# Two-layer recurrent decoder step on one core: the first output product is split around the last head norms, the router's counts and running counts take separate banks, and conditioning products move

## The diff under test

It touches five places.

1. In `ab`, the first column group of the output product is cut in two. The part over the delta rule heads runs before the HGRN2 `head_norms`, into four banks of ACT's ring, the part over the HGRN2 heads after `head_outputs`. DVE reads these four banks in place of ACT.
2. In the routing, `cond_product` of the first group stands ahead of the wait for `CHOSEN`; the counts have a bank of their own, and the running counts another, which DVE reads after it has told SP the order.
3. In the first layer's routing, where four conditioning groups are made (the second layer's has two), the turns of the last two follow `gather(0)`.
4. ACT runs a one-column activation with the function that comes next (`table_of`) ahead of the router's sigmoid, and another with the square root after the experts.
5. After the last pass, DVE finishes x tile by tile, where it did so in two halves of four tiles.

```diff
+                pe.wait_ge(gdn_heads_ready, 1)
...
+                banks = [bank_for_act() for _ in range(4)]
+                def output_of_heads(first):
+                    w = next_slot().rearrange("p (k n) -> p k n", n=BANK)
+                    for mt, b in enumerate(banks):
+                        for kk in range(first, first + HEADS):
+                            mm = pe.matmul(b[:, 0:T], w[:, kk - first, mt * P:(mt + 1) * P], h[:, kk * T:(kk + 1) * T],
+                                           start=(kk == 0), stop=(kk == DK - 1))
...
+                output_of_heads(0).then_inc(weights_used, 1)
                 pe.wait_ge(norms_ready, 2)
                 head_norms(NRH, range(HEADS))
+                from_dve()
+                output_of_heads(HEADS)
+                slot_read(act_full)
...
+                groups = COND_ROUTE[layer] + COND_RANK[layer]
+                cond_product()
                 from_dve()
                 b = bank_for_dve()
                 for c, (at, k_) in enumerate(tiles):
-                    pe.matmul(b[:, 0:E], ones[0:k_, :], CHOSEN[0:k_, c * E:(c + 1) * E], start=(c == 0), stop=(c == TILES - 1))
-                upto = b[:, E:E + TILES * E]
+                    mm = pe.matmul(b[:, 0:E], ones[0:k_, :], CHOSEN[0:k_, c * E:(c + 1) * E], start=(c == 0), stop=(c == TILES - 1))
+                mm.then_inc(dve_full, 1)
+                upto = bank_for_dve()[:, 0:TILES * E]
...
-                conditioning(COND_ROUTE[layer] + COND_RANK[layer])
+                cond_product()
+                cond_turn()
+                cond_turn()
+                for _ in groups[2:]:
+                    cond_product()
...
                 gather(0)
+                for _ in groups[2:]:
+                    cond_turn()
...
-                    from_dve()
-                    projections(h, DK, 2, bank_for_dve, dve_full)
+                    projections(h, DK, 1, bank_for_dve, dve_full)
...
+            def table_of(func):
+                act.activation(table[:, :], eps, func)
...
+                table_of(ACT.Sigmoid)
                 experts(layer)
+                table_of(ACT.Sqrt)
...
-                cp(count, b[:, 0:E])
                 stt(key, b[:, 0:E], float(E), MK("tie"), ALU.mult, ALU.add)
-                freed(cp(upto, b[:, E:E + TILES * E]))
+                freed(cp(count, b[:, 0:E]))
...
                 done(cp(by_rank[0:1, :], rank[0:1]), order_ready)
+                b = bank()
+                freed(cp(upto, b[:, 0:TILES * E]))
...
-                for half_ in range(2):
-                    outputs(half_).then_inc(x_ready, 4)
-                    n.up(x_ready, 4)
+                for kk in range(DK):
+                    b = bank()
+                    xk = x[:, kk * T:(kk + 1) * T]
+                    stt(xk[:, 0:PROMPT], b[:, 0:PROMPT], modv[:, 40 + kk, 0:1], xk[:, 0:PROMPT], ALU.mult, ALU.add)
+                    of_samples = TMP[:, kk * C:(kk + 1) * C]
+                    freed(tt(v3(of_samples, SEQS), v3(b[:, PROMPT:T], SEQS), spread(modv[:, 40 + kk, 1:MODS], 2, SEQ_LEN), ALU.mult))
+                    tt(xk[:, PROMPT:T], xk[:, PROMPT:T], of_samples, ALU.add).then_inc(x_ready, 1)
+                n.up(x_ready, DK)
```

More of the change, by code:

```diff
@@ L209, in trunk_program @@
         rs = sb("rs", T)
+        table = sb("table", 1)
         overflow = ctx.enter_context(nc.sbuf_tensor("overflow", [1, 2], mybir.dt.int32))
@@ L2527, in _ @@
                 for kk in range(DK):
-                    b = bank()
-                    residual(b, kk, 16, freed).then_inc(x_ready, 1)
+                    if layer == 0 and kk < 4:
+                        i = N_OUTPUT_BANK + kk
+                        residual(bank_of_act(i), kk, 16, lambda ins: freed_of_act(ins, i)).then_inc(x_ready, 1)
+                    else:
+                        residual(bank(), kk, 16, freed).then_inc(x_ready, 1)
                     dve.wait_ge(x_ready, n.up(x_ready))
```

14 lines of the change are left out of this document (added).

## What the kernel has to compute

```
for layer in 0, 1:
    mod = silu(c) @ w_ada[layer] + b_ada[layer]          # per sequence: shift, scale, gate, twice
    h = rmsnorm(x) * (1 + scale) + shift
    layer 0: o_a = gated delta rule heads (4),  o_a = rmsnorm(o_a) * gdn_norm * silu(z)
             o_b = HGRN2 heads (4),             o_b = rmsnorm(o_b) * hgrn_norm * silu(hgate)
             out = concat(o_a, o_b) @ ab_w_out
    layer 1: out = Mamba-2 SSD mixer(h) @ ssd_w_out
    x = x + gate * out
    h = rmsnorm(x) * (1 + scale') + shift'
    scores = sigmoid(h @ router_w); 2 experts of 16 per token, both in one of 4 groups
    x = x + gate' * sum over the chosen experts of weight * (silu(h @ w_gate) * (h @ w_up)) @ w_down
y = rmsnorm(x)
```

## The kernel as it stood

| | |
|---|---|
| median of 3 runs | 1359.41 us |
| profiled execution | 1358.92 us |
| its span, first to last instruction | 1357.0 us |
| around the span | 1.92 us |
| mean granted TensorE clock | 0.973 |
| PE busy / DVE / ACT / POOL | 92% / 42% / 21% / 4% of the span |

### One profiled run, no edit

The page is one execution under the profiler, slowest core; times in us unless marked ns, Lnnn a source line. Parts: engine busy times, 40 slices in busy tenths (PEclk is TensorE's granted clock), DMA queues, the critical chain, the costliest instruction groups (busy, mean ns, idle before and its releaser), DMA issues.

```text
span 1357.0 us, 19563 instructions
## 1 busy us (share of the span) xinstructions
PE 1242.3 (92%) x7954; PEld 720.1 (53%) x7954; DVE 570.7 (42%) x1302; ACT 282.6 (21%) x530; POOL 52.9 (4%) x43
## 2 busy tenths in 40 slices
PE   5988999998989999999799999999998789999995
PEld 2565777764644444444366655556565434444442
DVE  1534663545261223322544565787402612233224
ACT  2333223220131000000133231344100310000001
POOL 0000000000000000000000021332000000000000
PEclk9999999997989999999999999999999899999998
DMA  9503213479649999998642243344713399999970
GB/s 389 246 0 125 82 63 125 147 305 361 266 160 419 418 418 419 420 417 331 261 163 84 84 153 126 118 153 186 279 51 122 149 418 419 418 419 419 420 314 40
DMA packets 53135, 336.14 MB, mean 248 GB/s; under 512 B 5185, under 2 KB 5697, under 8 KB 15537
## 3 DMA queue, kind: packets, MB, share of 16 engines
q1 hardware_dynamic: 51664, 323.45, 59.3%
q0 software_dynamic: 1376, 11.36, 2.2%
HBM read 318.83 MB, written 15.96 MB: 247 GB/s over the span
## 4 chain that ended last, share of the span: by engine, by line
PE 81%; DVE 8%; DMA 3%; issue 3%; ACT 2%; POOL 2%; SPq 1%; DVEq 0%; ACTq 0%; PEldq 0%
PE bank L1308 24%; PE bank L698 22%; PE bank L1275 5%; PE bank L1229 5%; PE bank L1343 5%; PE bank L718 3%; PE bank L778 2%; DMA pool<-w_ada_in 2%; DMA pool<-moe_w_up_in 1%; DVE pool L2338 1%; POOL pool L643 1%; PE bank L1150 1%; PE bank L749 1%; DVE x L2446 1%; PE bank L1167 1%
## 5 line engine op out<-in xcount | busy, mean ns | idle before, releaser
L698 PE MATMUL bank<-h,pool 128*128 128x320 f32 x1280 | 365.8, 443 | 10.6 <-ACT pool L1563 3.3
L1308 PE MATMUL bank<-pool 128*32 128x512 f32 (+1 forms) x2304 | 341.0, 594 | 15.0 <-PE bank L1308 6.5
L698 PEld LDWEIGHTS bank<-h,pool 128*128 128x128 f32 x1280 | 243.4, 193 | 126.1 <-issue 26.7
L1308 PEld LDWEIGHTS bank<-pool 128*32 128x32 f32 (+1 forms) x2304 | 106.8, 118 | 229.3 <-issue 215.1
L1343 PE MATMUL bank<-pool 128*128 128x320 f32 x256 | 76.1, 441 | 9.2 <-PE bank L1308 6.7
L1275 PE MATMUL bank<-pool 128*128 128x128 f32 (+1 forms) x768 | 77.3, 278 | 0.8 <-issue 0.8
L1275 PEld LDWEIGHTS bank<-pool 128*128 128x128 f32 (+1 forms) x768 | 74.0, 190 | 3.0 <-issue 1.0
L2446 DVE SCALAR_TENSOR_TENSOR x<-bank,mod,x 128x256 f32<-128x256 f32 x64 | 30.7, 479 | 103.8 <-PE bank L1343 103.8
L2446 DVE SCALAR_TENSOR_TENSOR x<-bank,pool,x 128x256 f32<-128x256 f32 x64 | 30.7, 479 | 103.7 <-PE bank L1343 103.7
L1343 PEld LDWEIGHTS bank<-pool 128*128 128x128 f32 x256 | 46.2, 189 | 50.7 <-issue 30.9
L1229 PE MATMUL bank<-pool 128*128 128x320 f32 x256 | 69.3, 433 | 0.3 <-PE bank L1229 0.3
(11 more groups left out here) (405 smaller groups left out, 1202.8 us busy)
## 6 DMA issues: line engine op xcount, KB each, us to landing
pool<-moe_w_gate_in SPq DMA_DIRECT2D x64, 1024.0 KB, 16.7
pool<-moe_w_up_in SPq DMA_DIRECT2D x64, 1024.0 KB, 17.8
pool<-moe_w_down_in SPq DMA_DIRECT2D x64, 1024.0 KB, 14.3
pool<-w_ada_in SPq DMA_DIRECT2D x48, 1024.0 KB, 8.6
pool<-ssd_w_in_in SPq DMA_DIRECT2D x20, 1024.0 KB, 7.9
pool<-ab_w_in_in SPq DMA_DIRECT2D x16, 1024.0 KB, 22.5
pool<-ssd_state_in SPq DMA_DIRECT2D x4, 2048.0 KB, 10.3
ssd_s_out<-pool SPq DMA_DIRECT2D x4, 2048.0 KB, 9.3
```

The lines of the kernel that those rows point to most:

```text
L698: mm = pe.matmul(b[:, 0:T], ws[kk // 4][:, kk % 4, mt * P:(mt + 1) * P], rhs[:, kk * T:(kk + 1) * T], start=(kk == 0), stop=(kk == nk - 1))
L1308: mm = pe.matmul(b[at:at + w_, :], lhs(kk0 + kk)[:, at:at + w_], ws[e][:, o_:o_ + BANK], start=(first and kk == 0), stop=(last and kk == p ...
```

## Timing with the edit

New time over old: 0.9931, so faster.

The changed kernel took 1351.74 us (median of 6 runs, 1350.95 to 1354.41), the kernel before beside it 1362.18 (6 runs, 1359.11 to 1364.81). The ratio is 0.9931, 95% interval 0.9915 to 0.9947, or 9.4 us. The kernel before has its highest median in the first set, 1362.18; in the later sets it is 1358.76 to 1361.24, so 9.4 us is rather on the high side. The profiled execution has a span of 1349.1 us, 7.9 less than before, at a mean clock of 0.977.

A forecast was written before the change was run, and what follows sets the result against it. PE work was taken as the bound (81% of the span), so only waits could go: 2.7 + 3.4 + 2.4 + 0.8 + 0.4 = 9.7 us off 1358.92 gave 1349.2, median 1349.7, range 1344.5 to 1356.5.

The forecast's parts named there:

- The split output product: First mixer's output product: delta rule half starts before the head norms; 2.7 us gained, bounds 5.1 and -3.6.
- The rival with the whole second half at the lower clock: Split product's second half runs at the lower clock throughout: -3.6 in place of 2.7, 1356.0 us; chance 0.06.
- the loads behind `mixer_done`: SP's routing constants and eight conditioning blocks, told 6 us later; the second column group hides them, otherwise up to 6 us.
- The counts: Routing: DVE ranks 2.3 us sooner in the first layer and 2.4 in the second; lower bound, nothing gained.
- The cover: PE's 2.22 us wait for DVE's choice of experts hides the 1.93 us conditioning product; gone if that takes 3.64.
- The prediction's sign for this step: In the changed profile, DVE's first ranking step 2.3 us after its choice of experts is told, where it is 3.6.
- Pass 0: Expert weights land earlier: first layer gains 3.4 us (bounds 1.3 and 5.8), held by loads; second layer gains 2.4.
- The step for the two turns: First layer's routing: two turns, 1.3 us, stay ahead of the gather, the last two go behind; gather 5.8 us earlier.
- Tables: Sigmoid's 1.28 us table load moves into ACT's 1.29 us wait in the routing; nothing gained or lost.
- the rival by it: ACT held up behind the new table load by another 1.28 us in each layer: 2.6 us less, 1352.3; chance 0.05.
- The end of the experts: Norm sum after the last pass ends 0.8 us sooner; in the first layer half is counted, 0.4 us.
- The step "tile by tile": After the last pass DVE takes 0.79 us a tile, eight ending at 1343.6; norm sum at 1344.7 against 1345.54.

The follow-up runs named there:

- the second set: The changed kernel timed once more, unchanged, against the kernel before: ratio 0.9941 (0.9921 to 0.9961), 8.0 us.
- one_bank: The changed kernel with counts and running counts in one bank again, read by DVE together ahead of the ranking: ratio 0.9950 to the kernel before.
- only_end: The kernel before with x finished tile by tile after the last pass, nothing else of the change: ratio 0.9999.
- only_split: The kernel before with the split output product alone: ratio 0.9982, 2.4 us.
- two_ahead: The changed kernel with two conditioning products ahead of the counts in place of one: ratio 0.9963 to the kernel before.

## Looking back

### Why the prediction was right

It gave 1349.7 us for the median and the kernel took 1351.74; against the kernel before beside it, it gave 9.7 us less and 9.4 came, 8.0 in the second set. The split and the earlier loads of pass 0 made nearly all of the gain, as it said; that the sum came so close is in part luck. By its own steps:

- **The split output product**, 2.7 us: 3.3 in this profile, 2.5 as a mean over all. First half, head norms and DVE's steps came as worked out. (DVE waited 5.98 us for the head norms; "some 5" was a slip, as the prediction's own times give 6: 327.37 + 0.82 against 322.13.) The clock cost the second half 1.8 us, where 2.36 was taken; over the ten profiles that half took 10.30 to 11.59 us, 1.5 to 2.8 more than at the upper clock. The rival with the whole second half at the lower clock did not come. That the loads behind `mixer_done` are hidden held too: the stretch to DVE's choice stayed at 38.45 us (38.53 before).
- **The counts**, ranking 2.3 and 2.4 us sooner: 2.06 and 2.26 behind the choice. The cover was there, but what made the ranking early was the running counts' own bank (1.1 us, `one_bank`) and the upper clock under the counts (0.91 us in place of 1.26, and the running counts behind them alike), not the product ahead. In the first layer the clock's share, some 1.1 us, hangs on the profile that one compares with: the old routing ranked 3.90 us behind the choice, 3.65 in `only_end` and 2.77 in `only_split`, where the clock was at the upper level; with the new routing the counts took 0.91 to 0.94 us in all eleven profiles. The prediction's sign for this step, a ranking 2.3 us after the choice is told, does not follow from its sum, which takes 2.3 off 3.6 and leaves 1.3; 1.6 came.
- **Pass 0**, 3.4 and 2.4 us: 3.05, and 2.37 from the norm sum on. That the loads and not PE hold the first layer was right, shown by the waits of 1.66 and 1.33 us and by `two_ahead` and `one_bank`. The size of the 3.05 holds the same 1.1 us; against `only_split` it is 1.9. The step for the two turns (1.3 us each way) missed the 3.3 us that they would have waited for DVE.
- **Tables**, nothing gained or lost: this held for ACT's waits. The copy stood 0.14 us late, and the sigmoid, which had started 0.24 us behind the strip sums (379.87 to 380.11), came right behind them; the choice moved by -0.08 and -0.14 us. Whether it holds for the whole is open: in the three profiles of the new routing without the sigmoid's table ahead, the second layer lost 1.0 us against the kernel before in place of gaining 2.4. The step looked at ACT's waits, and not at the clock at which PE runs beside them; the sum for the second layer took the transposes at 2.84 us, and in those three profiles they took 5.4. The Trainium skill, "ScalarE: Activation LUTs", section "What ACT_TABLE_LOAD costs", has another 1380 ns of drain for each switch; the rival by it did not come, since ACT paused on neither side of the load (the scaling ahead of it ended at 377.23, the load ran 377.25 + 1.28, the activation started at 378.54).
- **The end of the experts**, 0.8 and 0.4 us: 0.22 and 0.23 at the norm sum. The step "tile by tile" followed DVE alone to the last square and one last product. The other seven products were taken as done by then, but PE comes to the norm sum only behind the combine, 4.68 us, and needs 4.32 us for it; before, PE had stood idle for just 0.2 us of that. In the first layer PE's wait behind the norm sum took 5.57 us before (667.38 to 672.95, with one matmul in it) and 5.90 after, so nothing is left of the 0.23 in these two profiles. In the other twelve it took 5.15 to 5.66 us, with the old finish and with the new, so neither the 0.4 us nor a loss is shown; why PE waits is not shown either.
- What it could not give: this profile was 3.5 us later ahead of the first edit and 2.2 us quicker from the first experts' norm sum to the second mixer's, mostly by where the lower clock fell. In the rest the terms met 9.2 of 9.7 us; of these, 1.1 in the first layer and 0.8 at the split (3.3 against a mean of 2.5) hang on where the lower clock fell in these two profiles.

### What to carry to other kernels

Where two engines hand work back and forth and PE has independent work, spread that work over both waits and not over one: eight matmuls ahead of the head norms and eight behind were worth 5.6 us more here than sixteen ahead. Ahead of a reordering, list for each engine what it would do next at its own pace: the finish tile by tile brought nothing, because PE behind DVE was full, and two turns of 1.1 us together held PE for 3.3 us because their input waited in another engine's queue. A part that costs and brings nothing by its waits may still go with another clock for its neighbours, so take parts out one at a time before calling one idle. A gain read from two profiles holds the luck of both: look at the same stage in further profiles of the old code before putting it down to the change.

### What the hardware showed that was not expected

- The sigmoid's table load ahead of the router's copy went with a short stretch at the lower clock in all eight profiles, its absence with one of over 13 us in all three with the new routing. The stretches begin before the load does, and the three long ones are also the three that begin last; the cause is open.
- Identical code ahead of the first edit reached the last turn between 317.79 and 323.35 us. That spread, 5.6 us, is more than any part of the change is worth. In the earliest of them PE's clock stood at the lower level for 17.1 us up to there, in the latest for 30.7.
- After a wait of 2.32 us for a load, the next product fell to the lower clock and took 5.32 us in place of 3.65: 1.67 us on top of the wait. After waits of 1.66 and 1.33 us in the changed kernel's first profile the same product kept the upper clock (3.65 us).
